# One decoder block on eight cores: reordered mixer and copies, and in the second half the embedding of row tile 5 ahead of the last output tile

## The diff under test

Nothing is computed differently in the large; the work is put in another order, in seven places.

1. "su" 7 goes ahead of "cb" 0.
2. The rotations stand behind gc 1, 4, 6 and 7 in place of 1, 4, 5 and 6; carry stands behind gc 3 (the last one), and only in m = 0.
3. The first FFN of m = 1 takes 4 column tiles with th 0 before th 1, not 5.
4. In m = 1, pg 5 and pe 5 go ahead of output tile 7 (they were behind it, in m = 0 they stay there).
5. In m = 1, ACT's cast of tile 7 stands behind the sigmoid of gate 6 (it stood behind that of gate 5).
6. In m = 0, ACT's square of embedding 5 goes behind the copy of transpose 7.
7. For LayerNorm 1, DVE's L1049 goes; its variance is left unscaled, and POOL scales it and adds eps in an instruction of its own, with a wait on itself, before the power.

```diff
-CAST_BEHIND = {0: 3, 1: 4, 2: 5, 4: 6, 5: 7}
+ROT_BEHIND = (1, 4, 6, 7)
+CAST_BEHIND = [{0: 3, 1: 4, 2: 5, 4: 6, 5: 7}, {0: 3, 1: 4, 2: 5, 4: 6, 6: 7}]
...
-    out = half(0) + su(0, 4) + half(1) + su(4, 7) + cb(0) + su(7, 8) + [("ut", q) for q in range(4)]
+    out = half(0) + su(0, 4) + half(1) + su(4, 8) + cb(0) + [("ut", q) for q in range(4)]
...
-    n = 4 if (m, st) == (0, 0) else 5
+    n = 4 + st
...
-        embed_at = {3: (0,), 4: (1,), 5: (2, 3), 6: (4,), 7: (5, 6)}
+        embed_at = {3: (0,), 4: (1,), 5: (2, 3), 6: (4,) + (5,) * m, 7: (5,) * (1 - m) + (6,)}
...
             pool.wait_ge(s_var, n + 1)
+            if ln == 1:
+                pool.tensor_scalar(st[:, 3:4], st[:, 3:4], 1.0 / 1024, 16 * EPS, ALU.mult, ALU.add).then_inc(s_vs, 1)
+                pool.wait_ge(s_vs, 8 * m + s + 1)
             pool.tensor_tensor(st[:, 5:6], st[:, 3:4], MHALF, ALU.pow).then_inc(s_rstd, 1)
...
-                elif ln == 3 and s == 7:
+                elif ln == 3 and s == 7 and m == 0:
+                    square(m, 3, 5, None)
                     gate(m, 6)
...
-                if s != 6:
+                if (m, s) != (0, 6):
                     gate(m, s)
-                if s in CAST_BEHIND:
-                    cast(m, 2, CAST_BEHIND[s])
-            elif kind == "pe":
+                if s in CAST_BEHIND[m]:
+                    cast(m, 2, CAST_BEHIND[m][s])
+            elif kind == "pe" and key[1:] != (0, 5):
                 square(key[1], 3, key[2], None)
...
-            chain(dve.scalar_tensor_tensor(out=st[:, 2:3], in0=st[:, 1:2], scalar=st[:, 1:2], in1=eps, op0=ALU.mult,
-                                           op1=ALU.subtract))
+            if l != 1:
+                chain(dve.scalar_tensor_tensor(out=st[:, 2:3], in0=st[:, 1:2], scalar=st[:, 1:2], in1=eps, op0=ALU.mult,
+                                               op1=ALU.subtract))
...
+                if l == 1:
+                    dve.scalar_tensor_tensor(out=st[:, 3:4], in0=st[:, 1:2], scalar=st[:, 0:1], in1=st[:, 4:5],
+                                             op0=ALU.mult, op1=ALU.add).then_inc(s_var, 1)
+                    return
...
-                if th == 1 and ft in (1, 4, 5, 6):
-                    rotate_out(m, (1, 4, 5, 6).index(ft))
-                    if ft == 6:
-                        carry(m)
+                if th == 1 and ft in ROT_BEHIND:
+                    rotate_out(m, ROT_BEHIND.index(ft))
+                if th == 1 and ft == 3 and m == 0:
+                    carry(m)
```

More of the change, by code:

```diff
@@ L369, in build_program @@
     s_rstd = sem("rstd_done")
+    s_vs = sem("mixer_variance_scaled")
     s_y = sem("ln_done")
```

## What the kernel has to compute

```
x = LN1(alpha*x + 0.5 * swiglu(x, ffn1))
x = LN2(alpha*x + token_mixer(x))
x = LN3(alpha*x + 0.5 * swiglu(x, ffn2))
x = LN4(alpha*x + (p @ ple_w_in) * sigmoid(x @ ple_w_gate))

swiglu(x):      gate, up = split(x @ w_in); (silu(gate) * up) @ w_out      # 1024 -> 2*2816 -> 1024
token_mixer(h): cb, cc, ch, su, g_conv, g_ssm = split(h @ w_in)
                y_conv = (cb * causal_conv3(cc * ch)) @ conv_w_out
                s = gelu(s5_scan(su))      # 32 groups, 64 complex states each, scanned over the sequence
                ga, gb = split(s @ w_glu); y_ssm = ga * sigmoid(gb)
                (sigmoid(g_conv) * y_conv + sigmoid(g_ssm) * y_ssm) @ w_out
```

## Where the time went without the edit

| what | us |
|---|---|
| median of 3 runs of the kernel before | 1460.44 (1460.4 to 1460.97) |
| the profiled execution, its own time | 1458.58 |
| its span, slowest core (core 4) | 1457.5 |
| spans of the eight cores | 1452.0 to 1457.5 |
| PE busy on core 4 | 1397.2 (96%) |
| DVE, ACT, POOL busy | 713.5, 419.6, 154.4 |

### One profiled run, no edit

How to read it: one execution, slowest core, us unless ns; L and a number is a source line. 1 busy time by engine, 2 the same in 40 slices (tenths; PEclk the granted TensorE clock), 3 DMA queues, 4 the chain that set the end, 5 groups by cost and what they waited for, 6 DMA issues and landing times.

```text
span 1457.5 us, 20143 instructions; the slowest of 8 cores (1452.0 to 1457.5 us)
## 1 busy us (share of the span) xinstructions
PE 1397.2 (96%) x7013; PEld 655.6 (45%) x7152; DVE 713.5 (49%) x1182; ACT 419.6 (29%) x606; POOL 154.4 (11%) x214
## 2 busy tenths in 40 slices
PE   5999999999999999999989999999989999999995
PEld 2444444444444444444434444444444444444442
DVE  1688534379468212136742122435865751212577
ACT  2113323332326311124331111333233351111333
POOL 1110000000003101011220100000000211100122
PEclk9999999999999999999999999999999999999998
DMA  9986850325823598271497993012374309863211
GB/s 142 151 137 129 139 144 1 87 45 87 138 59 51 98 167 134 50 102 37 93 174 126 209 171 58 1 58 51 66 131 101 58 29 157 139 123 44 44 53 64
DMA packets 52577, 140.29 MB, mean 96 GB/s; under 512 B 20992, under 2 KB 29184, under 8 KB 47360
## 3 DMA queue, kind: packets, MB, share of 16 engines
q0 software_dynamic: 32768, 106.96, 46.0%
q1 hardware_dynamic: 19712, 32.03, 7.1%
HBM read 235.45 MB, written 10.49 MB: 169 GB/s over the span
## 4 chain that ended last, share of the span: by engine, by line
PE 82%; DVE 9%; DMA 4%; issue 3%; ACT 1%; POOL 1%; DVEq 0%; ACTq 0%; POOLq 0%
PE psall L593 38%; PE psall L606 21%; PE psall L656 4%; PE psall L742 4%; PE psall L778 3%; DVE arena L1016 3%; DMA arena<-ffn_w_in 2%; PE psall L755 2%; PE psall L644 2%; PE psall L747 2%; DMA arena<-x_t 2%; DVE arena L1040 2%; PE psall L663 1%; PE psall L574 1%; DVE arena L1065 1%
## 5 line engine op out<-in xcount | busy, mean ns | idle before, releaser
L593 PE MATMUL psall<-arena 128*128 128x512 bf16 x2759 | 611.2, 380 | 24.5 <-DMA arena<-x_t 15.5
L593 PEld LDWEIGHTS psall<-arena 128*128 128x128 bf16 x2816 | 275.0, 98 | 353.9 <-issue 27.8
L1251 DVE TENSOR_TENSOR arena<-arena,psall 128x512 bf16<-128x512 f32 x176 | 120.8, 688 | 387.8 <-ACT arena L880 373.6
L606 PE MATMUL psall<-arena 128*128 128x512 bf16 x1378 | 306.4, 379 | 1.6
L880 ACT ACTIVATE arena<-psall 128x512 f32<-128x512 f32 x176 | 105.2, 598 | 463.3 <-PE psall L593 423.9
L606 PEld LDWEIGHTS psall<-arena 128*128 128x128 bf16 x1408 | 137.2, 98 | 162.3
L834 ACT ACTIVATE arena<-arena 128x1024 bf16<-128x1024 f32 (+1 forms) x64 | 67.6, 1057 | 233.2 <-DVE arena L1040 233.2
L1040 DVE SCALAR_TENSOR_TENSOR arena<-arena,psall 128x1024 f32<-128x1024 f32 x48 | 58.6, 1221 | 136.8 <-PE psall L606 124.5
L475 POOL TENSOR_TENSOR arena<-arena 128x1 f32<-128x1 f32 x64 | 71.7, 1121 | 374.7 <-DVE arena L1054 374.7
L1016 DVE TENSOR_TENSOR arena<-arena 128x16 f32<-128x16 f32 (+8 forms) x188 | 98.7, 525 | 20.6 <-ACT arena L875 2.8
L452 POOL DMA_DIRECT2D arena<-ffn_w_in x88 | 47.3, 546 | 469.0 <-PE psall L593 385.8
(11 more groups left out here) (126 smaller groups left out, 944.2 us busy)
## 6 DMA issues: line engine op xcount, KB each, us to landing
arena<-ffn_w_in POOLq DMA_DIRECT2D x88, 512.0 KB, 11.0
arena<-ffn_w_out POOLq DMA_DIRECT2D x8, 1536.0 KB, 20.1
arena<-ffn_w_out POOLq DMA_DIRECT2D x8, 1280.0 KB, 19.3
arena<-x SPq DMA_DIRECT2D x16, 512.0 KB, 19.6
arena<-mix_w_g_ssm POOLq DMA_DIRECT2D x8, 1024.0 KB, 10.5
out<-arena SPq DMA_DIRECT2D x15, 512.0 KB, 2.6
arena<-mix_w_g_conv POOLq DMA_DIRECT2D x8, 768.0 KB, 7.4
arena<-ln_g SPq DMA_DIRECT2D x8, 512.0 KB, 4.2
```

Of the source, the lines that this page charges most:

```text
L593: ins = pe.matmul(bank(key, h), lhsT=w[:, k, 128 * h:128 * h + 128], rhs=XT[:, k, th * 512:(th + 1) * 512], start=k == 0, stop=k == 7)
L606: ins = pe.matmul(bank(key, h), lhsT=H[:, k, s * 128:(s + 1) * 128], rhs=WOUT[:, k, h * 512:(h + 1) * 512], start=k == 0, stop=k == NF - 1)
L1251: free(dve.tensor_tensor(H[:, f, th * 512:(th + 1) * 512], TMPA[u % 2], bank(key, 1), ALU.mult), key)
```

## Forecast, written ahead of the run

PE, 96% of the last core, was taken as the bound, with its waits and clock; -1.9 - 3.25 - 2.0 - 3.7 + 4.5 = -6.35 us gave 1452.2 profiled, 1454.1 against the median, 8-in-10 range 1448.5 to 1459.2.

## Measured

Change in run time: -0.57%.

| | us, median | range | ratio to before |
|---|---|---|---|
| before, 6 runs beside it | 1460.58 | 1458.37 to 1460.97 | |
| changed kernel, 6 runs | 1452.18 | 1451.16 to 1452.73 | 0.9943 (0.9931 to 0.9956) |

The changed kernel is faster, by 8.4 us (0.6%) between the medians; 6.35 were forecast. In some executions the cores of a die run at a lower clock and take 2% or more longer; the medians, ratios and profiles in this document are of the others. The profiled executions took 1458.58 and 1451.96, 6.6 apart, where I had worked out 1452.2.

What follows compares the result with a forecast made beforehand.

Steps and rivals of the forecast that it cites:

- part 1: Start of each mixer: "su" 7 ahead of "cb" 0 removes PE's two waits for ACT's read; -1.9 us.
- part 2: Mixers: moved rotations and carry give -7.65 us at full speed, less 4.4 for clock falls in two new gaps; -3.25 us.
- part 3: LayerNorm 1, paced by DVE: dropping L1049 saves 0.25 us per tile, five tiles per half; -2.0 us, between nothing and 2.5.
- part 4: From m = 0 into m = 1: earlier copy saves 1.5 us, new unit order nearly removes the 2.35 us weight wait; -3.7 us.
- part 5: End of m = 1: reordering costs +2.3 us and a clock fall ahead of pg 6 +2.2; +4.5 us, up to +9.5.
- the price of the clock: PE's fall from 2.4 to 1.2 GHz behind a gap of some 3.2 us: 2.2 us each, between 1.67 and 2.72.
- the rival of the late XT: Early m = 1: PE asks one unit sooner for XT's second half; slower if landing takes 19 us, 1463.4 and more; chance 0.07.
- The premise on the gaps: PE's idle gaps: 2.35 us leaves the clock up, 3.90 brings it down, so gaps of about 3.2 us count as falls.
- the end eats it: Rival, end of m = 1: pg 6 and pg 7 both at half rate, 5.0 us more, 1459.1, no difference; chance 0.13.
- The sum against the median: Whole kernel: 1452.2 us for the profiled execution, which before lay 1.86 below the median, so 1454.1 against the median.
- The rival in which the rotations give nothing: Mixers: rotation 3 ends later, all Gelus wait, the moved rotations and carry give nothing; 1457.3 us, chance 0.13.
- The rival in which the clock holds: New gaps in mixers and end: no clock fall, taking 6.6 us off, 1447.5; chance 0.17.

Runs made afterwards that it cites:

- the end alone: Kernel before with only the end of m = 1 changed: pg 5 and pe 5 ahead of output tile 7, cast behind gate 6; 1464.3 us, ratio 1.0025.
- the mixer alone: Kernel before with only the mixer's order changed: su 7 ahead of cb 0, rotations and carry moved; 1455.49 us, ratio 0.9970.
- the units alone: Kernel before with only the order of the FFN units of m = 1 changed (4 column tiles with th 0, not 5); 1455.7 us, ratio 0.9977.
- LayerNorm 1 alone: Kernel before with only LayerNorm 1's statistics changed (L1049 gone, POOL scales), one execution; "mo" to second FFN 31.16 to 31.18 us in m = 0, was 32.33.
- the filled gap: Changed kernel with 14 products of zeros added into y 2 while PE waits for y 3's banks; 1448.26 us, ratio 0.9923.
- the square alone: Kernel before with only the square of embedding 5 in m = 0 put behind the copy of transposes 7, one execution; slowest core's span 1461.2 us.

## Looking back

### Why the prediction came out as it did

Point by point, each term against the profiled execution of core 4 and the mean of the cores.

| | forecast | core 4 | mean |
|---|---|---|---|
| part 1 | -1.9 | -2.2 | -2.2 |
| part 2 | -3.25 | -2.6 | -3.4 |
| part 3 | -2.0 | -2.55 | -2.5 |
| part 4 | -3.7 | -3.45 | -2.8 |
| part 5 | +4.5 | +5.6 | +4.5 |
| start | 0 | -1.35 | -0.1 |
| sum | -6.35 | -6.6 | -6.5 |

(In m = 1 parts 1 and 2 share a stage; part 1 is taken there as the 1.1 of m = 0.) The sum of the profiled execution was met to 0.3 us, but on core 4 partly by luck: its 1.35 us at the start belong to no part of the change and stand against a dearer end.

- *Part 1* was a little under-sized. I had counted the two waits; the stage gave 0.15 us more in each half.
- *Part 2*: the order on DVE and PE came as worked out. y 3's gap is 3.13 us where I had 3.1, and the "gs" product stands at 375.06, where I had 375.0 at full speed and 377.2 with the price of the clock. Of that, 2.45 us is a start that came sooner (1.35 + 1.10 of the table of stages), so counted from the same start it is 377.5 against 377.2. By stages, full speed is worth 87.62 - 83.83 = 3.8 and 120.21 - 114.91 - 1.1 = 4.2 on core 4, together 8.0 against 7.65. The step that was off is the price of the clock: 2 x 2.2 was charged, core 4 paid 2.63 + 2.73, the mean of the cores 2.9 in all, and in 5 of the 16 gaps (two cores in m = 0, three in m = 1) it didn't fall at all. That the mean came to -3.4 all the same is luck: in the kernel before, too, most cores had paid less for their falls than core 4, so full speed is worth 6.3 us in the mean, not 7.65, and two misses of 1.3 and 1.5 us cancel. The Trainium skill, "TensorE: Matmul & The Clock Gate", "What's actually happening", has the activity monitor running freely against the kernel. Cores that answer an equal gap differently, as here and in the end alone, agree with that.
- *Part 3* was mis-sized: -2.0 for -2.55. I had gone short of my own upper value because POOL now runs two instructions. The power takes 0.55 us beside DVE's sum, which reads PSUM, in place of 1.46 beside L1065. The Trainium skill, "SBUF — State Buffer", "SBUF: two separate sides", has a GpSimd instruction wait for a DVE instruction with two SBUF inputs; by it the sum was -2.5, and the rows agree.
- *Part 4*: the square gave the 1.5 us, and 0.35 more that came with part 3's edit. The units took the wait for weights away but left 0.76 us for XT, for which I had 0.1: PE asked 9.5 us behind the issue, as worked out, and the transfer took 10.1 to 10.3, not 9.6. This is the rival of the late XT in small, and the wait of L593 for x_t that the prediction named as a sign of being wrong; it cost 0.7 us and not 10.
- *The premise on the gaps*, that 2.0 to 2.35 us leave the clock up and only 3.90 brings it down, was read on core 4 alone. On core 6 of the same execution the gap ahead of pg 7 of m = 0 brings it down:

```profile
729.57 5.30 PE L778 MATMUL psall<-arena 128*128 128x512 bf16 x16 [2.16 <-ACT arena L820]
```

  In the five kernels here that leave this gap as it was (before, the end alone, the mixer alone, the units alone, LayerNorm 1 alone) pg 7 takes 5.30 us in place of 3.61 on 13 of 40 cores; in the seven that move the square and so close the gap to 0.5 to 0.7 us, on none of 56. So the square also takes away a fall of 1.7 us that some cores paid, for which part 4 has no term, and the length of a gap alone does not say whether the clock falls.
- *Part 5* has the mechanism of the forecast: the copy ends 3.43 us behind DVE's sum (forecast 3.45), pg 6 starts at 3.7, the cast directly behind the sigmoid. The order costs 2.4 to 2.5 us, for which I had 2.3. The mis-sized term is the clock again: 2.2 charged, 1.5 to 2.0 paid on six cores and 3.1 on cores 4 and 5, where the transposes, the embedding product and the start of pg 7 were slow as well. On core 4 that goes some way towards the rival "the end eats it", but pg 7 took 3.78 us, where the rival asks for 7.2.
- *The sum against the median* was the largest miss: 1.6 of the 1.9 us between 1454.1 and 1452.18 come from the step that added to the profiled forecast the 1.86 us by which the execution before lay below its median; the one after lay only 0.2 below.

The rival in which the rotations give nothing is refuted by the mixer alone and the filled gap. The rival in which the clock holds is true of 5 of the 24 new gaps (8 cores, two mixers and the end), not as a whole.

### What to carry to other kernels

Work without a dependence is worth most beside a latency chain: pg 5 filled the LayerNorm of tile 7, and moved ahead of it, it left PE idle and cost a second time through the clock. Where two waits stand in a row, shortening the first can hand all of it to the second, as the square alone did, and where a gap can't be closed, products with zeros can turn a clock that falls on some cores into a fixed time, if the next gap is looked at too.

### What the runs showed of the hardware that I had not expected

- One gap, different clocks. Behind an idle 3.35 us at the end, PE ran slowly on 8 of 8 cores in the changed kernel and on 5 of 8 with the end alone, and at three different prices (0, 1.3 and 3.8 us).
- Shorter gaps were enough on some cores. Behind 2.0 to 2.2 us ahead of pg 7 of m = 0 the clock fell on 13 of 40. Behind 2.43 us at the end it fell on 5 of 8 with the gap ahead of it filled, and on 2 of 8 in the changed kernel. Where the clock had held through the 3.35 us with the end alone, it held through this one too, on 3 of 3.
- POOL's instruction on 128x1 took 0.55 us beside a DVE instruction that reads PSUM, and 1.46 beside one with two SBUF inputs, where it ended 0.4 us behind that one.
- The cores reach their first mixer between 256.7 and 262.5 us, from run to run and with no edit in that stretch. That spread is over half of what the whole change brought, and the slowest core was often the one that came late. Its cause wasn't tried; PE waits there for transfers of XT (14.0 us in all on core 4, three times).

```profile
PE psall L599 <- DMA arena<-x_t: 14.0, 3, 12.0
```
